# Stick-breaking and sparse-attention trunk: order of the segment copies, the transposes and the next group's work in the attention stage

**Trace summary.** How to read it: one execution, slowest core, us unless ns; L and a number is a source line. 1 busy time by engine, 2 the same in 40 slices (tenths; PEclk the granted TensorE clock), 3 DMA queues, 4 the chain that set the end, 5 groups by cost and what they waited for, 6 DMA issues and landing times. The chain is left out here.

```text
span 968.4 us, 14830 instructions; the slowest of 8 cores (962.1 to 968.4 us)
## 1 busy us (share of the span) xinstructions
PE 878.1 (91%) x5575; PEld 802.6 (83%) x5575; DVE 637.6 (66%) x990; ACT 543.6 (56%) x903; POOL 210.4 (22%) x264
## 2 busy tenths in 40 slices
PE   4999999978999988996979999999986899899995
PEld 3788888977888888896979999999975799677774
DVE  6753642446867778786745565565568579688885
ACT  7342521357887888986344424433457456367674
POOL 4500000036675766642510000000000011100000
PEclk9999999977999999999989999999997899999998
DMA  8122232330000000000434457654423356269993
GB/s 261 33 66 82 93 119 65 99 93 1 2 11 1 12 1 1 2 1 11 145 107 153 153 174 242 230 160 152 148 78 99 111 202 219 81 208 327 319 317 115
DMA packets 43856, 113.62 MB, mean 117 GB/s; under 512 B 5488, under 2 KB 5792, under 8 KB 43776
## 3 DMA queue, kind: packets, MB, share of 16 engines
q1 hardware_dynamic: 42704, 110.54, 35.8%
q0 software_dynamic: 1072, 2.05, 1.1%
HBM read 112.05 MB, written 0.52 MB: 116 GB/s over the span
## 5 line engine op out<-in xcount | busy, mean ns | idle before, releaser
L2891 ACT CAST WHI<-W 128x1024 fp32r<-128x1024 f32 (+1 forms) x76 | 78.0, 1026 | 144.4 <-PE PS L3038 107.0
L147 PE MATMUL PS<-XH,WHI 128*128 128x512 f32 (+3 forms) x392 | 123.7, 356 | 23.5 <-DVE WLO L334 14.8
L2962 DVE TENSOR_TENSOR WLO<-W,WHI 128x1024 fp32r<-128x1024 f32 (+1 forms) x76 | 91.8, 1208 | 43.9 <-ACT WHI L2891 42.9
L147 PE MATMUL PS<-XL,WHI 128*128 128x512 f32 (+3 forms) x392 | 120.3, 347 | 0.0
L147 PE MATMUL PS<-XH,WLO 128*128 128x512 f32 (+3 forms) x392 | 120.3, 347 | 0.0
L3038 PE MATMUL PS<-XH,WHI 128*128 128x304 f32 x352 | 108.3, 308 | 6.4 <-DVE WLO L2962 6.4
L329 ACT CAST WHI<-W 128x1024 fp32r<-128x1024 f32 (+1 forms) x45 | 46.6, 1037 | 117.5 <-PE PS L147 104.3
L3038 PE MATMUL PS<-XH,WLO 128*128 128x304 f32 x352 | 106.7, 303 | 0.0
L3038 PE MATMUL PS<-XL,WHI 128*128 128x304 f32 x352 | 106.7, 303 | 0.0
L2634 DVE TENSOR_TENSOR rppr<-PS,rppr 128x384 fp32r<-128x384 f32 (+2 forms) x160 | 85.8, 561 | 30.2 <-ACT rppr L2420 28.7
L147 PEld LDWEIGHTS PS<-XH,WHI 128*128 128x128 f32 (+1 forms) x392 | 73.6, 193 | 33.1 <-issue 11.9
(11 more groups left out here) (380 smaller groups left out, 2203.1 us busy)
## 6 DMA issues: line engine op xcount, KB each, us to landing
lstridedr<-tail_w SPq DMA_DIRECT2D x69, 512.0 KB, 11.3
W<-w SPq DMA_DIRECT2D x60, 512.0 KB, 3.8
W<-nsa_in SPq DMA_DIRECT2D x20, 512.0 KB, 3.6
W<-sb_in SPq DMA_DIRECT2D x16, 512.0 KB, 4.9
H<-x SPq DMA_DIRECT2D x8, 512.0 KB, 11.9
W<-cmp_strips SPq DMA_DIRECT2D x8, 512.0 KB, 3.5
W<-nsa_out SPq DMA_DIRECT2D x8, 512.0 KB, 3.7
lstridedr<-sb_queries SPq DMA_DIRECT2D x8, 512.0 KB, 5.5
```

Source lines behind the costliest of these rows:

```text
L147: last = nc.tensor.matmul(out[:, span.psum(part)], w[:, k, :], x[:, k, part], start=(k == 0 and w is whi and x is xh), stop=(k == n - 1 an ...
L2891: nc.scalar.copy(m.WHI[:, s % 2, 0:depth(s), :], m.W32[:, s % 2, 0:depth(s), :]).then_inc(high, 1)
L2962: nc.vector.tensor_tensor(m.WLO[:, s % 2, 0:depth(s), :], m.W32[:, s % 2, 0:depth(s), :], m.WHI[:, s % 2, 0:depth(s), :].bitcast(F32), ALU ...
```

**Old kernel.**

| what | value |
|---|---|
| time, median of 3 runs | 970.34 us (969.85 to 971.19) |
| time of the profiled execution | 969.95 us |
| its span, slowest core (the others from 962.1) | 968.4 us |
| TensorE busy, whole span | 878.1 us (91%) |
| ScalarE / VectorE / GpSimd busy, whole span | 543.6 / 637.6 / 210.4 us |
| TensorE busy, 345 to 400 us | 49.81 of 55.00 us |
| ScalarE / VectorE / GpSimd busy, 345 to 400 us | 46.82 / 43.16 / 36.51 us |
| granted TensorE clock, 208 to 228 us | 0.50 |
| granted TensorE clock, 232 to 248 us, and 345 to 455 us | 1.00 |

**Computes.**

```python
s_c = einsum('bqghd,bngd->bghqn', qc, kc) - slope * dist_c          # compressed keys
p_c = softmax(where(valid_c, s_c, NEG)) * valid_c
imp = einsum('bghqn,nj->bgqj', p_c, cmap)                           # importance of 64-token blocks
_, idx = top_k(where(forced, BIG, imp), n_sel)                      # 8 blocks per query
s_s = einsum(qc, keys of the chosen blocks) - slope * dist_s        # selected branch
s_w = einsum(qc, keys of the last 512 tokens) - slope * dist_w      # window branch
out = gate0 * p_c @ vc + gate1 * softmax(s_s) @ v_sel + gate2 * softmax(s_w) @ vw
```

**Change tried.** Four things are altered. ScalarE copies a segment's output out ahead of the step's exponentials, not behind them. In the step whose product opens a segment, TensorE makes both turns before the product; elsewhere turns and products still alternate. Items of the next group's work move by one or two steps: the compressed scores from step 7 to 9 of a group, what depends on them with it, the split of the last queries from 5 to 7 (GpSimd's half from 6 to 8), the key split and the ranking one step earlier, the first turn of the compressed probabilities from 9 to 8. The two transfers of `kext` get a semaphore each, waited for in steps 0 and 4, and the transfer of `qext` for group 1 is issued by GpSimd behind its preparatory work, at the head of its step 0, not ahead of it; the first scores no longer wait for it.

```diff
--- before.py
+++ after.py
@@ -2210,20 +2210,20 @@
 
 
 AHEAD = {
-    "act": {2: ("q_high", 0, 0), 3: ("q_high", 0, 1), 4: ("q_high", 1, 0), 5: ("q_high", 1, 1), 8: ("comp_exp",),
-            16: ("k_high", 1), 17: ("k_high_again", 1)},
-    "dve": {7: ("comp_scores",), 9: ("comp_total",), 17: ("rank",)},
-    "pool": {3: ("q_low", 0, 0), 4: ("q_low", 0, 1), 5: ("q_low", 1, 0), 6: ("q_low", 1, 1), 10: ("comp_probs",),
-             11: ("comp_adds",), 12: ("importance",), 17: ("k_low", 1, 0), 18: ("k_low", 1, 1)},
-    "pe": {7: ("comp_scores",)},
+    "act": {2: ("q_high", 0, 0), 3: ("q_high", 0, 1), 4: ("q_high", 1, 0), 7: ("q_high", 1, 1), 10: ("comp_exp",),
+            15: ("k_high", 1), 16: ("k_high_again", 1)},
+    "dve": {9: ("comp_scores",), 11: ("comp_total",), 16: ("rank",)},
+    "pool": {3: ("q_low", 0, 0), 4: ("q_low", 0, 1), 5: ("q_low", 1, 0), 8: ("q_low", 1, 1), 12: ("comp_probs",),
+             13: ("comp_adds",), 14: ("importance",), 17: ("k_low", 1, 0), 18: ("k_low", 1, 1)},
+    "pe": {9: ("comp_scores",)},
 }
 
 
 OWN_STEPS = {
-    "act": {9: ("comp_keep", 0), 11: ("comp_keep", 1)},
-    "dve": {10: ("comp_keep", 0), 12: ("comp_keep", 1)},
+    "act": {8: ("comp_keep", 0), 11: ("comp_keep", 1)},
+    "dve": {9: ("comp_keep", 0), 12: ("comp_keep", 1)},
     "pool": {3: ("comp_gate",)},
-    "pe": {9: ("comp_turn", 0), 11: ("comp_turn", 1)},
+    "pe": {8: ("comp_turn", 0), 11: ("comp_turn", 1)},
 }
 
 AGAIN = {
@@ -2272,6 +2272,7 @@
     ring_at = {use: n for n, use in enumerate(RING_USES)}
     STEPS = range(0, TOTAL + VALUE_LAG + 3)
 
+    kext_in = sems(nc, f"a{tag}", "kextin0", "kextin1")
     (qext_in, gated, scored, comp_scored, turned, summed, exped, p_high, comp_exped, comp_high, q_high, k_high,
      maxed, freed, comp_freed, comp_total, q_low, k_low, inverted, drained, rank_in, chain, scaled, comp_prob, comp_gated,
      pool_chain, important, mask_turned, masked, comp_turned, comp_low, added) = sems(
@@ -2391,7 +2392,7 @@
 
             def mask_keep(g):
                 if g:
-                    act.wait_ge(qext_in, 32 + 16 * g)
+                    act.wait_ge(qext_in, 16 * g)
                 act.wait_ge(mask_turned, g + 1)
                 dst = buf.queries[HD + SEL:HD + EXT, 4 * (g % 2) + 2:4 * (g % 2) + 4, :]
                 for first, cols in ((0, 3 * P), (3 * P, 2 * P)):
@@ -2438,10 +2439,10 @@
 
             extra(-1)
             for v in STEPS:
+                if segment_end(v) is not None:
+                    keep_output(segment_end(v))
                 if 1 <= v <= TOTAL:
                     exponentials(v - 1)
-                if segment_end(v) is not None:
-                    keep_output(segment_end(v))
                 if 0 <= v - TURN_LAG < TOTAL:
                     for k in range(2):
                         probs_high(v - TURN_LAG, k)
@@ -2543,9 +2544,10 @@
             steps = {"comp_probs": comp_probs, "comp_adds": comp_adds, "comp_gate": comp_gate, "importance": importance,
                      "q_low": queries_low, "k_low": keys_low}
             for b in (1, 0):
-                nc.gpsimd.dma_start(buf.kb[HD:HD + EXT, b, :], tables["kext"][:, b]).then_inc(qext_in, 16)
-            next_ext(1)
+                nc.gpsimd.dma_start(buf.kb[HD:HD + EXT, b, :], tables["kext"][:, b]).then_inc(kext_in[b], 16)
             for v in range(-1, STEPS.stop):
+                if v == 0:
+                    next_ext(1)
                 if 2 <= v < TOTAL + 2:
                     scale(v - 2)
                 for name, *rest in extra_steps("pool", v):
@@ -2678,7 +2680,7 @@
                     pe.wait_ge(q_low, 6 * g)
                     pe.wait_ge(q_high, 4 * g)
                 if g:
-                    pe.wait_ge(qext_in, 32 + 16 * g)
+                    pe.wait_ge(qext_in, 16 * g)
                 out = comp_psum(g)
                 for j in range(2):
                     half = slice(j * 5 * NCP, (j + 1) * 5 * NCP)
@@ -2719,8 +2721,8 @@
                 if u == 4:
                     pe.wait_ge(masked, g + 1)
 
-                if v == 0:
-                    pe.wait_ge(qext_in, 48)
+                if v in (0, 4):
+                    pe.wait_ge(kext_in[b], 16)
                 pe.wait_ge(k_low, 4 * g + 2 * (2 - b))
                 pe.wait_ge(k_high, 4 * g + 2 * (2 - b))
                 ring_free(ring_at["unit", v])
@@ -2800,8 +2802,13 @@
                 busy = 0 <= p < TOTAL // 2
                 if busy and not second:
                     closes = segment_of(p)[2]
+                opens = busy and not second and segment_of(p)[1]
                 for k in range(2):
-                    if 0 <= v - TURN_LAG < TOTAL:
+                    if opens and k == 0:
+                        for n in range(2):
+                            if v - TURN_LAG < TOTAL:
+                                turn(v - TURN_LAG, n)
+                    elif not opens and 0 <= v - TURN_LAG < TOTAL:
                         turn(v - TURN_LAG, k)
                     if not busy:
                         continue
```

**Forecast.** TensorE was taken to set the attention stage's pace, ScalarE close behind. The sum was 970.3 - 13.9 (waits removed) + 4.5 (new waits) + 0.6 (start) = 961.5 us, with 957.5 to 967 us in 8 of 10 cases.

**Effect.** The kernel now needs 1.3% less time.

The kernel takes 958.68 us (median; the profiled execution 958.04 us) against 970.77 us for the kernel before in the same comparison: a ratio of 0.9869, 95% interval 0.9852 to 0.9886; the medians are 12.1 us apart. In two of the experiments half or more of the executions were disturbed by a lower granted clock on one die and no ratio is to be had, so the experiments are compared first of all by a stretch of their profiled execution, in which none was.

What follows compares the result with a forecast made beforehand.

Steps and rivals of the forecast that it cites:

- 13.9 us of waits removed: Attention stage, segment boundaries: nearly all of TensorE's 13.9 us in 11 waits for ScalarE's output-bank copies can go.
- 4.5 us given back in new waits: Attention stage: 4 to 5 us of the 13.9 return as new waits for the exponentials and the turned parts.
- 0.6 us lost at the start: Attention stage start: a 0.60 us transfer issue moves into GpSimd's chain to the mask, making it 0.6 us slower.
- The order of the copies and the turns: Segment boundaries: copies ahead of exponentials and both turns ahead of the product leave 9 us gained after new waits.
- the moved work, put at nothing: Next group's work moved between steps: no amount of work changes, so zero, give or take 1 us.
- 1.5 us gained at each boundary: Segment boundaries: copies begin about 1.1 us earlier and turns fill some 0.4 us, against a mean wait of 1.26 us.
- the turns first fill what wait is left: Segment boundaries: both turns ahead of the product put some 0.4 us of TensorE's work into the remaining wait.
- Late exponentials: Boundary steps: exponentials end 1.17 us later, but TensorE has over 1 us of work, so a few tenths at most.
- ScalarE's busy share: Attention stage: ScalarE's total work stays the same and its busy share rises to about 0.9, giving some gain back.
- TensorE's wait for its first transfer: Attention stage start: the 5.4 us wait shortens by 1 to 2 us, without gain, as unit 4's scores await the mask.
- strongest way to a slower kernel: Boundary steps: ScalarE limits; late exponentials cost some 1.4 us against 1.26 at each of 11, giving 972.5 us; slower 0.05.

**Why the forecast held, and which of its terms missed.**

The time, 958.7 us, is inside the range given (957.5 to 967 us) and 2.8 us below the forecast of 961.5 us. The forecast summed three terms: 13.9 us of waits removed, 4.5 us given back in new waits, 0.6 us lost at the start. The steps that it came by did not all hold, and that the time came out so near is in part luck. The order of the copies and the turns, which were to do all of it for about 9 us, bring 8.3 us, and that only with 2 to 3 us of granted clock in it of which the forecast had nothing; the moved work, put at nothing, made up the rest.

**The main cause.** TensorE stood idle 13.8 us in 11 waits, at each change of segment, until ScalarE had copied the output bank out. Two loads stood in ScalarE's queue ahead of the copies when they fell due: the step's exponentials (1.1 us), and, in two of the three kinds of boundary, the splits of the next group's keys or queries. Between the first mask and the last copy the whole change saves 11.8 of 228.6 us. The copies ahead of the exponentials alone save 8.3 us (wait 4.7 us left), the moved work alone 7.5 us (8.1 us left), both together all of the 11.8 us (0.6 us left). Neither is the cause by itself: with only the order undone again in the changed kernel, 9.9 of the 11.8 us remain. It is the wait, and either way of relieving ScalarE's queue brings most of the saving. One reason is that each takes away all of the falls of the granted clock, worth 2.2 to 2.8 us: of the 4.0 us by which 8.3 and 7.5 exceed 11.8, more than half is this clock, counted twice.

**That nearly all of the 13.9 us of waits can go** came true: none is left. But the forecast got there by the order and the turns, and with these two alone 2.9 us of waits stay and the saving is 8.3 us. It set 1.5 us gained at each boundary against a mean wait of 1.26 us; the waits were not alike, 0.6 to 0.8 us at six boundaries and 1.7 to 2.2 us at five, and at the five 1.5 us is not enough.

**That the moved work is worth zero, give or take 1 us**, was the term that failed. It changes no amount of work, as the forecast said, but it changes what stands ahead of the copies: the key split (0.94 us) at the boundary in step 18 of a group and the query split (0.92 us) at the one in step 6. In the kernel before they stand there, the first ahead of the exponentials of step 18 (core 1), the second ahead of those of step 26 at 290.53 us, with the copies behind them:

```profile
265.84 0.94 ACT L2376 CAST rkar<-proj 64x896 fp32r<-64x896 f32 x1
```

```profile
289.58 0.46 ACT L2363 CAST rqr<-proj 64x320 fp32r<-64x320 f32 x1
290.05 0.46 ACT L2364 CAST rqr<-proj 64x320 fp32r<-64x320 f32 x1
```

The moved work saves 7.5 us alone, clock included, and 3.4 us on top of the order and the turns. Alone it shortened the first wait in step 18 from 1.94 to 0.55 us and that in step 6 from 2.18 to 1.10 us, and left that in step 14, which has no split ahead of it, at 0.60 us. No run moved the splits without the other items, so their share of the 7.5 us is read from these waits.

**That the turns first fill what wait is left, some 0.4 us at each boundary**, failed too. Most of what is filled there comes back one step later: with the copies first, the turns shortened the wait for the copies from 4.7 to 2.9 us and lengthened the wait of the next scores for the exponentials from 3.8 to 5.1 us, and the stretch did not change (220.3 us both). Beside the order and the moves they bring 0.1 us at most. Only with the copies still behind the exponentials do they bring something, 2.8 us without the moves and 2.4 us with them.

**That 4 to 5 us are given back in new waits** was near in size: on one core the wait of the scores for exponentials grew from 2.2 to 3.2 us, with 0.6 us more at the start of the stretch, and a new one of 2.9 us appeared, 4.5 us in all. Late exponentials were to cost a few tenths of a us, and do: 0.46 us, behind three of the 11 boundaries. ScalarE's busy share between 345 and 400 us was to rise to about 0.9 and went from 0.85 to 0.87. The place of the larger part was not foreseen. The 2.9 us are three waits for the probabilities that GpSimd scales, some 0.97 us each and one in each of the first three groups: the importances of the next group now stand in the same step as the adding of a segment's output, 1.54 us of it, with no scaling between the two. These waits are absent when only the copies and the turns are reordered, and 1.8 us when only the work is moved. That it is this pair in one step was read from the timeline and not tried by itself.

**That the transfer moved behind GpSimd's preparation costs 0.6 us at the start** was about right. The chain on GpSimd that ends in the first mask and the selected scores behind it grew from 12.25 to 13.14 us on the slowest cores; the mean over all cores to the first mask is 0.4 us later. TensorE's wait for its first transfer was to shorten by 1 to 2 us, to no gain; it went from 6.7 to 4.6 us in the mean, and on the cores where it had been longest this did give something back, which is why the mean loss is below 0.6 us.

**The granted clock was left out of the sum.** In the kernel before TensorE's granted clock fell from 1.00 to 0.50 for some 3.4 us behind some of the longer waits (1.7 to 2.2 us of idle time), 2.8 us of full clock lost per core in the mean; in the changed kernel it never falls in this stretch. With 13 products without use in each of five of the waits of the kernel before, and the copies no sooner done, the falls were gone and the stretch 2.2 us shorter. The Trainium skill ("TensorE: Matmul & The Clock Gate", section "What's actually happening") says that a hardware monitor sets the clock by how busy TensorE has been of late, and knows two levels, 1.2 and 2.4 GHz; this trace agrees, with 0.50 and 1.00 and nothing between them but windows that hold both.

Put together, for core 1, which had one fall of the clock: -13.8 us of waits for the copies, +1.0 and +0.6 for exponentials, +2.9 for GpSimd, -1.7 of clock make -11.0 us, against 10.7 us measured on this core (227.4 to 216.7 us). The forecast's strongest way to a slower kernel, late exponentials that hold up the score ring by more than the old wait, did occur, but with 0.46 us at three boundaries and not 1.4 us at each of the 11.

**What to carry to other kernels.**

When an engine waits for a short operation of another one, list everything that stands ahead of this operation in its queue when it falls due, work for later stages as well; here moving such work by one or two steps saved almost as much as reordering the step itself (7.5 against 8.3 us). Set a gain per wait against each wait and not against their mean. Work moved into a wait only pays if the next dependency isn't late for the same reason: look one step further before counting it. Judge parts of a change that serve one wait in all their combinations, since they do not add up: here 8.3 and 7.5 us made 11.8 us, as each of the two held the same 2 to 3 us of granted clock.

**What I had not expected of the hardware.**

Waits of TensorE of 1.7 to 2.2 us, amid steps in which it works nearly all the time, were enough for a fall of the granted clock from 1.00 to 0.50 at the same boundary on some cores and not on others: 1 fall on four of the cores, 2 on three and 3 on one. Each lasted some 3.4 us and cost 1.7 us of full clock, and the stretch of a core was 1.7 us longer for each (227.5, 229.2 and 230.9 us with 1, 2 and 3). Cheap products with no use, 1.66 us of them in a wait, prevented all of them, and the kernel was 1.9 us faster for it (ratio 0.9981, 0.9968 to 0.9993). The section "HAM oscillation — how this bites in real kernels" of the page "TensorE: Matmul & The Clock Gate" of the Trainium skill describes such falls for waits on transfers, of some 3 to 5 us; here it was another engine's copies that TensorE waited for, and 1.7 to 2.2 us were enough.
